# A two-block transformer kernel on one core: the products of the modulation weights leave the four column groups of the array, and those of the second half are split into high and low parts

## The chip, the cores and the metric

The kernel runs on one core of a Trainium2 chip. The metric is the device time of one execution in microseconds (us).

## The reference, cut to what matters

Two transformer blocks are computed on 256 tokens of width 1024. The diff touches only the start of the first block, where two conditioning vectors, `c` (for the tokens `x`) and `c_ctx` (for the context), are turned into six modulation vectors each:

```python
mod = (silu(c) @ w_mod + b_mod).reshape(bsz, N_MOD, D_MODEL)   # w_mod: 1024 x 6144, float32
mc = (silu(c_ctx) @ w_mod + b_mod).reshape(N_MOD, D_MODEL)
hc = modulate(rmsnorm(ctx, g_mix), mc[0], mc[1])               # h * (1 + scale) + shift
h = modulate(rmsnorm(x, g_mix), mod[:, 0], mod[:, 1])
mix_x = token_mixers(h @ w_in, ..., s_ctx_f, s_ctx_b)          # w_in: 1024 x 5632
x = x + mod[:, 2] * mix_x
h2 = modulate(rmsnorm(x, g_ffn), mod[:, 3], mod[:, 4])
x = x + mod[:, 5] * swiglu(h2, w_up, w_down)
```

The rest is a gated linear attention, a gating unit, five more FFNs and two attentions in the second block. None of it is changed.

## The kernel before

**Five programs.** Each engine has a program written out by hand (`pe_program`, `act_program`, `dve_program`, `pool_program`, `sp_program`). They are tied by semaphores: `sig(...)` names an event, `at(...)` is what a wait for it needs. Each engine runs its instructions in the order written, so what stands behind a waiting instruction waits too. PSUM's eight banks are handed out in turn (`BANK`).

**Weights.** `weight_plan()` lists every weight chunk in the order of use. `sp_program` issues one DMA for each entry (L2388) into one of ten 8 KB slots, entry j once the chunk ten places before it has been used. A `win` entry is 128 x 1024 (512 KB). Matmuls in full precision are too slow, so a chunk is split: ACT copies it to an fp32r tile WH (`split` in `act_program`, L1082), DVE subtracts that from the original (`split` in `dve_program`, L1628) and puts the difference WL over it, and PE adds three products, high x high, low x high and high x low (L375 to L377, L407 to L409, L735 to L737). `split_to(kind, i)` calls `split` up to five entries past the chunk named.

**Modulation chunks.** `w_mod` comes in 24 chunks of 256 columns, 1 MB each (128 x 2048). Eight (4 to 7, then 0 to 3; tiles MC) are loaded first of all and used by `mod_first`, before the first projection. The other 16 (8 to 23) are plan entries between the `win` chunks of the later projections, two or one for each pair of `win` entries, and are used by `mods`. All 24 are fp32 and not split (a `mod` entry is passed over by `split`). The stationary operand is SILC, the silu of the two vectors: columns 0 and 1 of 32, the others zero. `mod_chunk` puts the products of the eight 128-row parts k in turn into four groups of 32 columns of the array, and so into partitions 0, 32, 64 and 96 of the bank (L476); an fp32 matmul shows as two instructions in the trace. DVE copies the rows out (`mod_rows`, L1671), and with one more product against a 0/1 column (C_SEL) PE adds the four partial rows and turns them into columns (L465), or for the two gates into a row on all partitions (L461). DVE adds the bias (L1662) or the gate row (L1660).

**The order around it.** PE: chunks 4, 5, 6, the sums of squares of x (L442), 7, their spread (L431), 0, 1, the sums of ctx (behind POOL's additions, L2345), 2, spread, 3; then the first projections (`by_k_step`, L407 to L409), which need the modulated input of step k. DVE in the same time: rows copied, the modulated inputs (L1692, L1701), and between chunks 2 and 3 `split(1)`. Later, between the projections, PE runs `vb_chunk(1)`, `mods(8)`, `mods(9)`, `plain("OG", 0, 10)`, `gla_scores(0)` (L545, L553), `mods(10, 11)`, `gla_states(0)` (L569), `plain("OG", 1, 11)`, `gla_out(0)` (L589, L591), `mods(12)`, `mods(13)`, `plain("UU", 0, 12)`, and so on; from `mods(16)` to `mods(23)` one chunk goes with one projection pair (`plain`, 48 matmuls). ACT and DVE have their parts of the linear attention (L1219 to L1227, L1819 to L1836, L1852) in the same order, between their splits.

Of the kernel before, what the change touches and what calls it, by code (L numbers as in the profile page):

```python
# [12 lines left out]
P = 128  # L13
# [11 lines left out]

MW = 448

PARTS = {"up": 4, "sbv": 4, "mla": 4, "mod": 1, "down": 1, "wo": 1, "sbo": 1, "mlao": 1}


C_ID, C_ONE, C_TRI, C_NEG, C_INV, C_SGN, C_SEL, C_END = 0, 128, 256, 384, 512, 513, 514, 516
# [4 lines left out]
def weight_plan():  # L36

    plan = [("win", i, 1024) for i in range(20)]
    nxt = 8
    for i in range(10, 22):  # L40
        n = 2 if i < 14 else 1
        plan += [("mod", nxt + z, 2048) for z in range(n)]
        nxt += n
        plan += [("win", 2 * i + z, 1024) for z in range(2)]
    plan += [("wpa", i, 1024) for i in range(4)] + [("wpb", i, 1024) for i in range(4)]
    plan += [("wo", i, 1024) for i in range(8)]
    for v in range(7):
        if v == 2:
            plan += [("sbv", i, 1024) for i in range(8)]
            plan += [("sbqk", i, 1024) for i in range(16)]  # L50
            plan += [("sbo", i, 1024) for i in range(8)]
        elif v == 5:
            plan += [("mla", i, 2 * MW) for i in range(4)]
            plan += [("mlakv", i, 1024) for i in range(2)]
            plan += [("mlaq", i, 1024) for i in range(4)]
            plan += [("mlao", i, 1024) for i in range(8)]
        else:
            plan += [("up", UP * FFN[v] + i, 1024) for i in range(UP)]
            plan += [("down", FT * FFN[v] + i, 1024) for i in range(FT)]
    return plan  # L60
# [76 lines left out]
def build(nc, a, out):  # L137
# [3 lines left out]
    with ctx:  # L141
        base = [nc.sbuf_base]

        def at_(name, shape, off, dt=F32):
            return nc.alloc_sbuf_tensor_at(name, shape, dt, offset=off)

        def fixed(name, cols, dt=F32, shape=None):
            off = (base[0] + 31) // 32 * 32
            base[0] = off + cols * 4
            return at_(name, shape or [P, cols], off, dt)  # L150
# [3 lines left out]

        CST = fixed("CST", C_END)
        SM = fixed("SM", S_END)
        silc_at = (base[0] + 31) // 32 * 32
        SILC = fixed("SILC", 256, shape=[P, 8, 32])
        MOD = fixed("MOD", 96, shape=[P, 48, 2])
        VEC = fixed("VEC", 64)  # L160
        LBV = fixed("LBV", 48)

        STA = at_("STA", [P, 16, 8], silc_at)
        RP = fixed("RP", 16, shape=[P, 8, 2])
        x_at = (base[0] + 31) // 32 * 32
        X = fixed("X", 2048, shape=[P, 2, 1024])
# [36 lines left out]
        EPSV = VEC[:, 60:61]  # L203
        PIV = VEC[:, 61:62]
        EPS4 = VEC[:, 62:63]
        RAW2 = [at_(f"RAW2_{i}", [P, 2048], slot_at + 8192 * i) for i in range(SLOTS)]

        FIRST = (4, 5, 6, 7, 0, 1, 2, 3)
        MC = {i: at_(f"MC{i}", [P, 2048], slot_at + 8192 * z) for z, i in enumerate(FIRST)}
        XC = ph("XC", 80, [P, KD, T])  # L210
        MR = Ring([at_(f"MR{i}", [P, T], tmp_at + 9216 + 1024 * i) for i in range(2)])
        ROW = ph("ROW", 72, [P, 3, 512])
        WST = ph("WST", 78, [P, 4, P])
        HH = ph("HH", 0, [P, KD, T], F32R)
# [157 lines left out]
        def pe_program(pe, e):  # L372
# [79 lines left out]
            def mods_finish():  # L452

                while rows:
                    i = rows.pop(0)
                    b, empty = bank(("modt", i), ("mod", i))
                    pe.wait_ge(*at("mr", i))
                    pe.wait_ge(*empty)
                    mr = MR.of(("mr", i))
                    if i // 4 in (2, 5):  # L460
                        m = e.matmul(b[:, 0:T], CST[:, C_SEL:C_SEL + 1].to_broadcast([P, P]), mr[:, :],  # L461
                                     start=True, stop=True)
                    else:
                        for t in range(2):
                            m = e.matmul(b[:, 2 * t:2 * t + 2], mr[:, t * P:(t + 1) * P],  # L465
                                         CST[:, C_SEL:C_SEL + 2], start=True, stop=True)
                    m.then_inc(*sig("modt", i))

            def mod_chunk(i, w, come):

                b, empty = bank(("modp", i), ("mr", i))
                pe.wait_ge(*come)
                pe.wait_ge(*empty)
                for k in range(KD):
                    p0 = k % 4 * 32
                    m = e.matmul(b[p0:p0 + 32, 0:T], SILC[:, k, :], w[:, k * T:(k + 1) * T], start=(k < 4),  # L476
                                 stop=(k >= 4), skip_group_check=True)
                m.then_inc(*sig("modp", i))
                mods_finish()
                rows.append(i)  # L480

            def mod_first(i):
                mod_chunk(i, MC[i], (s_mod[i], 16))

            def mods(*chunks):
                for i in chunks:
                    j = chunk["mod", i]
                    mod_chunk(i, RAW2[slot[j]], (s_raw[slot[j]], 16 * (j // SLOTS + 1)))
                    used[j] = ("modp", i)


            pe.wait_ge(*CONST)
            pe.wait_ge(*at("act", "silc"))
            mod_first(4)
            mod_first(5)
            mod_first(6)
# [573 lines left out]
        def act_program(ac, e):  # L1070
            cursor = [0]

            def split(last):

                while cursor[0] <= min(last, len(plan) - 1):
                    j = cursor[0]
                    if plan[j][0] == "mod":
                        cursor[0] += 1
                        continue
                    s, c = slot[j], plan[j][2]  # L1080
                    ac.wait_ge(s_raw[s], 16 * (j // SLOTS + 1))
                    e.activation(WH[s][:, 0:c], RAW[s][:, 0:c], ACT.Copy).then_inc(*sig("hi", j))  # L1082
                    cursor[0] += 1

            def split_to(kind, i):

                split(chunk[kind, i if kind == "mod" else 2 * i + 1] + 5)

            def rows_in(n):

# [33 lines left out]

            ac.wait_ge(*at("dve", "eps"))
            ac.wait_ge(*CONST)
            c2 = SM[:, S_CC:S_CC + 16].rearrange("p (k c) -> p k c", c=2)
            e.activation(SILC[:, :, 0:2], c2, ACT.Silu).then_inc(*sig("act", "silc"))
            e.preload_act_table_set("sqrt_and_others")
            rows_in(0)  # L1130
            for k in range(KD):
# [484 lines left out]
        def dve_program(dv, e):  # L1616
            cursor = [0]

            def split(last):

                while cursor[0] <= min(last, len(plan) - 1):
                    j = cursor[0]
                    if plan[j][0] == "mod":
                        cursor[0] += 1
                        continue
                    s, c = slot[j], plan[j][2]
                    dv.wait_ge(*at("hi", j))
                    e.tensor_tensor(WL[s][:, 0:c], RAW[s][:, 0:c], WH[s][:, 0:c].bitcast(F32),  # L1628
                                    ALU.subtract).then_inc(*sig("lo", j))
                    cursor[0] += 1  # L1630

            def split_to(kind, i):

                split(chunk[kind, i if kind == "mod" else 2 * i + 1] + 5)

            def gather(nm, k):

# [27 lines left out]

            def mod_rows(i):
                mods_finish()
                mr, before = MR.take(("mr", i), ("modt", i))
                dv.wait_ge(*at("modp", i))
                dv.wait_ge(*after(before))  # L1670
                e.tensor_copy(mr[:, :], BANK.of(("modp", i))[:, 0:T]).then_inc(*sig("mr", i))  # L1671
                rows.append(i)

            def mods(*chunks):
# [29 lines left out]

            e.memset(EPSV, EPS)
            e.memset(EPS4, 4 * EPS)
            e.memset(PIV, 1.5707963267948966)
            e.memset(SILC[:, :, :], 0.0).then_inc(*sig("dve", "eps"))
            dv.wait_ge(*CONST)
            mod_rows(4)  # L1710
            for k in range(1, 7):
                gather("nx", k)
# [658 lines left out]
        def sp_program(sp, e):  # L2371
            e.dma_start(SM[:, :], a["small"]).then_inc(s_const, 16)
            e.dma_start(CST[:, :], a["cst"]).then_inc(s_const, 16)
            for z, i in enumerate(FIRST):
                if z == 1:
                    e.dma_start(XF[:, :, :], a["xf"]).then_inc(s_xf, 16)
                if z == 4:
                    e.dma_start(XC[:, :, :], a["ctx"]).then_inc(s_ctx, 16)
                e.dma_start(MC[i][:, :], a["mod"][i]).then_inc(s_mod[i], 16)
            for j, (kind, i, cols) in enumerate(plan):  # L2380
                if j >= SLOTS:
                    sp.wait_ge(*at(*used[j - SLOTS]))
                elif j >= 2:
                    sp.wait_ge(*at("modp", FIRST[j - 2]))
                n = PARTS.get(kind, 2)
                src = a[kind][i // n][:, i % n * cols:(i % n + 1) * cols]
                dst = RAW2[slot[j]] if kind == "mod" else RAW[slot[j]]
                e.dma_start(dst[:, 0:cols], src).then_inc(s_raw[slot[j]], 16)  # L2388
            for h in range(2):
                sp.wait_ge(*at("x", 7, h, 1))  # L2390
                e.dma_start(out[:, h, :], X[:, h, :]).then_inc(s_out, 16)
            sp.wait_ge(s_out, 32)
# [115 lines left out]
```

## Time and profile before

| what | value |
|---|---|
| median of 3 runs | 1565.52 us (1564.78 to 1566.25) |
| the profiled execution | 1565.52 us, span 1564.3 us |
| PE busy | 1489.1 us, 95% |
| DVE busy | 859.3 us, 55% |
| ACT busy | 756.3 us, 48% |
| mean granted clock of PE | 0.969 of full |
| DMA | 267.34 MB, mean 171 GB/s |

PE is TensorE's matmuls, PEld its weight loads, DVE is VectorE, ACT ScalarE, POOL GpSimd, SP the engine that issues the DMAs. Times in the trace count from the start of the span.

### The profile page before, as it was taken

Reading aid. Unit: us, or ns where it says so; the run is one execution under the profiler, and the core shown is the slowest. Engines: PE = TensorE matmul, PEld = TensorE weight load, DVE = VectorE, ACT = ScalarE, POOL = GpSimd, SP = SyncE. Lnnn points to the kernel's source line nnn. Section 1 sums busy time; section 2 is a strip of 40 time slices with the busy share of each in tenths; the row PEclk is TensorE's granted clock in tenths of the full one; section 3 lists DMA queues with packets and bytes.
Section 4 is the critical chain, followed back from the end, with each engine's and each line's share of the span. In section 5 each row is a group of like instructions: output and inputs, shape, how many; then the busy total and the mean of one; then the engine's idle time right before and its main releaser. Section 6 shows DMA issues by size and latency. Waiting matters only on the chain.

```text
span 1564.3 us, 19718 instructions
## 1 busy us (share of the span) xinstructions
PE 1489.1 (95%) x8114; PEld 1249.2 (80%) x8114; DVE 859.3 (55%) x1185; ACT 756.3 (48%) x1088; POOL 27.0 (2%) x78
## 2 busy tenths in 40 slices
PE   6998999998999999999999899999999989899998
PEld 3997878886888878888788688887888878778886
DVE  2627553677555475554545655556555455665553
ACT  3424224444455355544556554545455466555542
POOL 1000000000000000000012000000000000000000
PEclk8899788999999999999999999999999989999999
DMA  9226454544555555556532455555555542335552
GB/s 382 98 82 258 160 176 155 209 142 153 185 181 189 189 177 184 186 186 195 189 119 98 151 187 184 182 193 174 185 187 185 187 160 81 108 126 183 189 187 95
DMA packets 69930, 267.34 MB, mean 171 GB/s; under 512 B 7760, under 2 KB 8016, under 8 KB 66384
## 3 DMA queue, kind: packets, MB, share of 16 engines
q1 hardware_dynamic: 67680, 259.13, 49.8%
q10 hardware_dynamic: 2160, 6.95, 1.3%
q8 instruction: 64, 1.05, 0.3%
q14 instruction: 26, 0.21, 0.1%
HBM read 265.00 MB, written 1.05 MB: 170 GB/s over the span
## 4 chain that ended last, share of the span: by engine, by line
PE 85%; DVE 7%; ACT 5%; issue 2%; DMA 1%; POOL 0%; ACTq 0%; SPq 0%; POOLq 0%; DVEq 0%
PE PS L719 21%; PE PS L735 13%; PE PS L737 13%; PE PS L736 13%; PE PS L375 4%; PE PS L376 4%; PE PS L377 4%; DVE WL L1628 2%; ACT WH L1082 2%; PE PS L703 2%; PE PS L591 1%; PE PS L589 1%; PE PS L407 1%; PE PS L409 1%; PE PS L408 1%
## 5 line engine op out<-in xcount | busy, mean ns | idle before, releaser
L1628 DVE TENSOR_TENSOR WL<-RAW,WH 128x1024 fp32r<-128x1024 f32 (+1 forms) x440 | 532.1, 1221 | 350.8 <-ACT WH L1082 350.3
L1082 ACT ACTIVATE WH<-RAW 128x1024 fp32r<-128x1024 f32 (+1 forms) x440 | 453.6, 1054 | 288.1 <-DMA RAW<-in_up 164.5
L735 PE MATMUL PS<-WH,XH 128*128 128x512 f32 (+1 forms) x928 | 385.1, 415 | 28.0 <-DVE WL L1628 15.0
L737 PE MATMUL PS<-WH,XL 128*128 128x512 f32 (+1 forms) x928 | 364.8, 393 | 0.0
L736 PE MATMUL PS<-WL,XH 128*128 128x512 f32 (+1 forms) x928 | 363.5, 392 | 0.0
L735 PEld LDWEIGHTS PS<-WH,XH 128*128 128x128 f32 x928 | 175.9, 190 | 82.3 <-DVE WL L1628 19.8
L737 PEld LDWEIGHTS PS<-WH,XL 128*128 128x128 f32 x928 | 175.3, 189 | 38.1
L736 PEld LDWEIGHTS PS<-WL,XH 128*128 128x128 f32 x928 | 176.6, 190 | 28.1
L719 PE MATMUL PS<-WH,GH 128*128 128x512 f32 x440 | 137.4, 393 | 0.0
L719 PE MATMUL PS<-WH,GL 128*128 128x512 f32 x440 | 135.7, 390 | 0.0
L719 PE MATMUL PS<-WL,GH 128*128 128x512 f32 x440 | 135.7, 390 | 0.0
L719 PEld LDWEIGHTS PS<-WH,GL 128*128 128x128 f32 x440 | 82.6, 188 | 17.4
L719 PEld LDWEIGHTS PS<-WL,GH 128*128 128x128 f32 x440 | 82.6, 188 | 17.4
L719 PEld LDWEIGHTS PS<-WH,GH 128*128 128x128 f32 x440 | 81.2, 188 | 17.2
L2098 DVE SCALAR_TENSOR_TENSOR GG<-PS,RP,SL 128x256 f32<-128x256 f32 x88 | 42.5, 483 | 89.5 <-ACT SL L1380 89.5
L1387 ACT ACTIVATE GH<-PS 128x256 fp32r<-128x256 f32 x110 | 42.4, 385 | 94.6 <-PE PS L703 94.6
L375 PE MATMUL PS<-HH,WH 128*128 128x256 f32 x224 | 67.4, 301 | 0.0
L376 PE MATMUL PS<-HL,WH 128*128 128x256 f32 x224 | 66.0, 294 | 0.0
L377 PE MATMUL PS<-HH,WL 128*128 128x256 f32 x224 | 65.8, 294 | 0.0
L703 PE MATMUL PS<-CST,GG 128*128 128x128 f32 x220 | 59.0, 272 | 0.0
L1380 ACT ACTIVATE SL<-PS,RP 128x256 f32<-128x256 f32 x88 | 41.8, 475 | 28.4 <-PE PS L737 28.4
L375 PEld LDWEIGHTS PS<-HH,WH 128*128 128x128 f32 x224 | 45.7, 204 | 3.5 <-issue 3.3
(353 smaller groups left out, 1910.6 us busy)
## 6 DMA issues: line engine op xcount, KB each, us to landing
RAW<-in_up SPq DMA_DIRECT2D x220, 512.0 KB, 4.6
RAW<-in_down SPq DMA_DIRECT2D x110, 512.0 KB, 3.3
RAW<-in_win SPq DMA_DIRECT2D x44, 512.0 KB, 6.3
RAW<-in_mod SPq DMA_DIRECT2D x16, 1024.0 KB, 6.9
MC<-in_mod SPq DMA_DIRECT2D x8, 1024.0 KB, 17.0
RAW<-in_sbqk SPq DMA_DIRECT2D x16, 512.0 KB, 4.7
GROW<-in_grow ACTq DMA_DIRECT2D x9, 512.0 KB, 4.7
RAW<-in_wo SPq DMA_DIRECT2D x8, 512.0 KB, 4.1
```

Of the source, the lines that this page charges most:

```text
L375: e.matmul(out_, lh, rh, start=first, stop=False)
L376: e.matmul(out_, lh, rl, start=False, stop=False)
L377: return e.matmul(out_, ll, rh, start=False, stop=last)
L703: m = e.transpose(o_[:, y * P:(y + 1) * P], gg[:, y * P:(y + 1) * P], IDN)
L719: m = e.matmul(b2[n][:, :], l, r[:, n * 512:(n + 1) * 512], start=(first and z == 0), stop=(last and z == 2), skip_group_check=True)
L735: e.matmul(o_[:, 0:n], l, w[:, s], start=(k == 0), stop=False, skip_group_check=True)
L736: e.matmul(o_[:, 0:n], l, wl[:, s], start=False, stop=False, skip_group_check=True)
L737: m = e.matmul(o_[:, 0:n], ll, w[:, s], start=False, stop=(k == KD - 1), skip_group_check=True)
L1082: e.activation(WH[s][:, 0:c], RAW[s][:, 0:c], ACT.Copy).then_inc(*sig("hi", j))
L1387: e.activation(GH[:, 2 * j:2 * j + 2, h * P:(h + 1) * P], two(BANK.of(("gt", v, j, h))[:, 0:T]), ACT.Copy).then_inc(*sig("gh", v, j, h))
L1628: e.tensor_tensor(WL[s][:, 0:c], RAW[s][:, 0:c], WH[s][:, 0:c].bitcast(F32), ALU.subtract).then_inc(*sig("lo", j))
L2098: m = e.scalar_tensor_tensor(gg[:, :], u, RP[:, v, h:h + 1], sl[:, :], ALU.mult, ALU.mult)
```

## The change

- Of the 24 modulation chunks all are now accumulated over the eight parts k in one place of the array and the same rows of PSUM. The first eight stay fp32, with a stationary operand of two columns (`mod_first`).
- The other 16 become two plan entries of 512 KB each, which ACT and DVE split as all others. The silu is split too (SILH: high in two columns, low in two more), so a matmul has four stationary columns and gives four rows; for each k there is one with the high and one with the low part of the weights.
- The rows copied out and the matmuls that turn them are 2 or 4 partitions instead of 128; C_SEL is filled accordingly.
- SILC is no longer padded with zeros; the copy and the subtraction that make SILH are new, and PE's first matmul waits for the latter.

```diff
-PARTS = {"up": 4, "sbv": 4, "mla": 4, "mod": 1, "down": 1, "wo": 1, "sbo": 1, "mlao": 1}
+PARTS = {"up": 4, "sbv": 4, "mla": 4, "down": 1, "wo": 1, "sbo": 1, "mlao": 1}
...
-        plan += [("mod", nxt + z, 2048) for z in range(n)]
+        plan += [("mod", 2 * nxt + z, 1024) for z in range(2 * n)]
...
-        SILC = fixed("SILC", 256, shape=[P, 8, 32])
+        SILC = fixed("SILC", 16)
+        SILH = fixed("SILH", 32, F32R, [P, 8, 4])
...
-        MR = Ring([at_(f"MR{i}", [P, T], tmp_at + 9216 + 1024 * i) for i in range(2)])
+        MR = Ring([at_(f"MR{i}", [4, T], tmp_at + 9216 + 1024 * i) for i in range(2)])
...
+                    nr = 4 if i >= 8 else 2
                     mr = MR.of(("mr", i))
                     if i // 4 in (2, 5):
-                        m = e.matmul(b[:, 0:T], CST[:, C_SEL:C_SEL + 1].to_broadcast([P, P]), mr[:, :],
+                        m = e.matmul(b[:, 0:T], CST[0:nr, C_SEL:C_SEL + 1].to_broadcast([nr, P]), mr[0:nr, :],
                                      start=True, stop=True)
                     else:
                         for t in range(2):
-                            m = e.matmul(b[:, 2 * t:2 * t + 2], mr[:, t * P:(t + 1) * P],
-                                         CST[:, C_SEL:C_SEL + 2], start=True, stop=True)
+                            m = e.matmul(b[:, 2 * t:2 * t + 2], mr[0:nr, t * P:(t + 1) * P],
+                                         CST[0:nr, C_SEL:C_SEL + 2], start=True, stop=True)
...
-            def mod_chunk(i, w, come):
-
+            def mod_first(i):
                 b, empty = bank(("modp", i), ("mr", i))
-                pe.wait_ge(*come)
+                pe.wait_ge(s_mod[i], 16)
                 pe.wait_ge(*empty)
                 for k in range(KD):
-                    p0 = k % 4 * 32
-                    m = e.matmul(b[p0:p0 + 32, 0:T], SILC[:, k, :], w[:, k * T:(k + 1) * T], start=(k < 4),
-                                 stop=(k >= 4), skip_group_check=True)
+                    m = e.matmul(b[0:2, 0:T], SILC[:, 2 * k:2 * k + 2], MC[i][:, k * 256:k * 256 + 256],
+                                 start=(k == 0), stop=(k == KD - 1))
                 m.then_inc(*sig("modp", i))
                 mods_finish()
                 rows.append(i)
 
-            def mod_first(i):
-                mod_chunk(i, MC[i], (s_mod[i], 16))
-
             def mods(*chunks):
                 for i in chunks:
-                    j = chunk["mod", i]
-                    mod_chunk(i, RAW2[slot[j]], (s_raw[slot[j]], 16 * (j // SLOTS + 1)))
-                    used[j] = ("modp", i)
+                    b, empty = bank(("modp", i), ("mr", i))
+                    pe.wait_ge(*empty)
+                    for k in range(KD):
+                        w, wl, split = weights("mod", 2 * i + k // 4)
+                        pe.wait_ge(*split)
+                        c = slice(k % 4 * 256, k % 4 * 256 + 256)
+                        e.matmul(b[0:4, 0:T], SILH[:, k, :], w[:, c], start=(k == 0), stop=False)
+                        m = e.matmul(b[0:4, 0:T], SILH[:, k, :], wl[:, c], start=False, stop=(k == KD - 1))
+                    m.then_inc(*sig("modp", i))
+                    used[chunk["mod", 2 * i]] = used[chunk["mod", 2 * i + 1]] = ("modp", i)
+                    mods_finish()
+                    rows.append(i)
...
-            pe.wait_ge(*at("act", "silc"))
+            pe.wait_ge(*at("dve", "silc low"))
...
-                    if plan[j][0] == "mod":
-                        cursor[0] += 1
-                        continue
...
-            e.activation(SILC[:, :, 0:2], c2, ACT.Silu).then_inc(*sig("act", "silc"))
+            e.activation(SILC[:, :], SM[:, S_CC:S_CC + 16], ACT.Silu).then_inc(*sig("act", "silc"))
+            c2 = SILC[:, :].rearrange("p (k c) -> p k c", c=2)
+            ac.wait_ge(*at("act", "silc"))
+            e.activation(SILH[:, :, 0:2], c2, ACT.Copy).then_inc(*sig("act", "silc high"))
...
-                e.tensor_copy(mr[:, :], BANK.of(("modp", i))[:, 0:T]).then_inc(*sig("mr", i))
+                e.tensor_copy(mr[0:nr, :], BANK.of(("modp", i))[0:nr, 0:T]).then_inc(*sig("mr", i))
...
-            e.memset(PIV, 1.5707963267948966)
-            e.memset(SILC[:, :, :], 0.0).then_inc(*sig("dve", "eps"))
+            e.memset(PIV, 1.5707963267948966).then_inc(*sig("dve", "eps"))
             dv.wait_ge(*CONST)
+            dv.wait_ge(*at("act", "silc high"))
+            e.tensor_tensor(SILH[:, :, 2:4], SILC[:, :].rearrange("p (k c) -> p k c", c=2),
+                            SILH[:, :, 0:2].bitcast(F32), ALU.subtract).then_inc(*sig("dve", "silc low"))
...
-                dst = RAW2[slot[j]] if kind == "mod" else RAW[slot[j]]
-                e.dma_start(dst[:, 0:cols], src).then_inc(s_raw[slot[j]], 16)
+                e.dma_start(RAW[slot[j]][:, 0:cols], src).then_inc(s_raw[slot[j]], 16)
...
-    cst[:, C_SEL:C_SEL + 2] = np.tile(np.eye(32, 2), (4, 1))
+    cst[0:4, C_SEL:C_SEL + 2] = np.tile(np.eye(2), (2, 1))
```

## Rows read from the trace of the kernel before

**Rows 1.** The page: busy us, share, instructions; split groups: busy, mean ns | idle before.

```profile
PE 1489.1 (95%) x8114; PEld 1249.2 (80%) x8114; DVE 859.3 (55%) x1185; ACT 756.3 (48%) x1088; POOL 27.0 (2%) x78
...
L1628 DVE TENSOR_TENSOR WL<-RAW,WH 128x1024 fp32r<-128x1024 f32 (+1 forms) x440 | 532.1, 1221 | 350.8 <-ACT WH L1082 350.3
L1082 ACT ACTIVATE WH<-RAW 128x1024 fp32r<-128x1024 f32 (+1 forms) x440 | 453.6, 1054 | 288.1 <-DMA RAW<-in_up 164.5
```

**Rows 2.** Windows: length, busy of PE, PEld, DVE, ACT, POOL, clock, DMA share, GB/s.

```profile
20.00:40.00 20.00, 18.04 (x123) 11.64 (x122) 7.89 (x22) 7.78 (x18) 4.35 (x6) 0.78 1.01 414
...
60.00:80.00 20.00, 20.00 (x169) 20.00 (x168) 8.00 (x14) 6.51 (x9) 0.00 (x0) 1.00 0.31 106
...
160.00:180.00 20.00, 19.58 (x194) 16.90 (x193) 16.16 (x31) 7.25 (x11) 2.65 (x2) 0.98 0.53 187
...
220.00:240.00 20.00, 20.00 (x95) 16.51 (x88) 3.98 (x6) 1.98 (x3) 0.00 (x0) 0.64 0.30 106
```

**Rows 3.** Order of time, 7 to 46 us: start, length, instructions [idle before <- releaser].

```profile
13.90 1.94 PE L476 MATMUL PS<-MC,SILC 128*32 128x256 f32 x16 [4.56 <-DMA MC<-in_mod]
...
27.91 1.07 PE L476 MATMUL PS<-MC,SILC 128*32 128x256 f32 x16
...
31.41 1.01 PE L442 MATMUL PS<-CST,ACC 128*128 128x1 f32 x4 [1.88 <-POOL ACC L2345]
...
39.19 2.36 DVE L1628 TENSOR_TENSOR WL<-RAW,WH 128x1024 fp32r<-128x1024 f32 x2 [0.73 <-ACT WH L1082]
...
41.54 0.42 DVE L1671 COPY MR<-PS 128x256 f32<-128x256 f32 x1
...
42.01 1.02 PE L465 MATMUL PS<-CST,MR 128*128 128x2 f32 x4 [2.06 <-DVE MR L1671]
...
43.67 0.41 PE L407 MATMUL PS<-HH,WH 128*128 128x256 f32 x1
43.88 0.41 PE L408 MATMUL PS<-HL,WH 128*128 128x256 f32 x1
...
45.55 0.58 PE L407 MATMUL PS<-HH,WH 128*128 128x256 f32 x1 [1.03 <-DVE WL L1628]
```

**Rows 4.** PE in order of time at the joints between 156 and 288 us.

```profile
156.38 0.70 PE L461 MATMUL PS<-MR,CST 128*128 128x256 f32 x2 [3.63 <-DVE MR L1671]
...
255.28 2.62 PE L633 MATMUL PS<-CST,SG 128*128 128x1 f32 x16 [2.23 <-ACT SG L1269]
...
286.82 1.07 PE L476 MATMUL PS<-RAW,SILC 128*32 128x256 f32 x16
287.82 0.39 PE L375 MATMUL PS<-HH,WH 128*128 128x256 f32 x1
```

**Rows 5.** Line L476: least, median and greatest ns; first and last start.

```profile
L476 PEld LDWEIGHTS PS<-RAW,SILC x256: 106/110/177, 150.8 to 302.0; 128*32 128x32 f32 x128
...
L476 PE MATMUL PS<-MC,SILC x128: 379/634/637, 7.4 to 38.4; 128*32 128x256 f32 x128
```

**Rows 6.** Windows around the changes of the clock, columns as in rows 2.

```profile
30.00:32.00 2.00, 0.59 (x3) 0.60 (x4) 2.00 (x4) 0.91 (x3) 1.21 (x2) 0.77 0.98 395
...
48.00:52.00 4.00, 4.00 (x23) 4.00 (x22) 3.62 (x11) 1.53 (x4) 0.00 (x0) 0.56 0.00 0
```

**Rows 7.** PE in order of time: 32 fp32 instructions of 128 columns.

```profile
141.40 3.74 PE L602 MATMUL PS<-VTC,Kc 128*128 128x128 f32 x32
144.89 0.36 PE L375 MATMUL PS<-WH,HH 128*128 128x256 f32 x1
```

**Rows 8.** PE in order of time: fp32r matmuls of a projection.

```profile
288.16 0.28 PE L377 MATMUL PS<-HH,WL 128*128 128x256 f32 x1
288.28 0.28 PE L375 MATMUL PS<-HH,WH 128*128 128x256 f32 x1
```

**Rows 9.** The chain that ended last, inside gla_out, before and after the clock falls.

```profile
180.00 0.36 PE PS L591 x2
...
186.43 0.62 PE PS L591 x2
```

More of the change, by code:

```diff
@@ L156, in build @@
         SM = fixed("SM", S_END)
-        silc_at = (base[0] + 31) // 32 * 32
-        SILC = fixed("SILC", 256, shape=[P, 8, 32])
+        SILC = fixed("SILC", 16)
+        SILH = fixed("SILH", 32, F32R, [P, 8, 4])
         MOD = fixed("MOD", 96, shape=[P, 48, 2])
@@ L161, in build @@
         LBV = fixed("LBV", 48)
-        STA = at_("STA", [P, 16, 8], silc_at)
+        STA = fixed("STA", 128, shape=[P, 16, 8])
         RP = fixed("RP", 16, shape=[P, 8, 2])
@@ L205, in build @@
         EPS4 = VEC[:, 62:63]
-        RAW2 = [at_(f"RAW2_{i}", [P, 2048], slot_at + 8192 * i) for i in range(SLOTS)]
         FIRST = (4, 5, 6, 7, 0, 1, 2, 3)
@@ L1085, in split_to @@
             def split_to(kind, i):
-                split(chunk[kind, i if kind == "mod" else 2 * i + 1] + 5)
+                split(chunk[kind, 2 * i + 1] + 5)
             def rows_in(n):
@@ L1126, in act_program @@
             ac.wait_ge(*CONST)
-            c2 = SM[:, S_CC:S_CC + 16].rearrange("p (k c) -> p k c", c=2)
-            e.activation(SILC[:, :, 0:2], c2, ACT.Silu).then_inc(*sig("act", "silc"))
+            e.activation(SILC[:, :], SM[:, S_CC:S_CC + 16], ACT.Silu).then_inc(*sig("act", "silc"))
+            c2 = SILC[:, :].rearrange("p (k c) -> p k c", c=2)
+            ac.wait_ge(*at("act", "silc"))
+            e.activation(SILH[:, :, 0:2], c2, ACT.Copy).then_inc(*sig("act", "silc high"))
             e.preload_act_table_set("sqrt_and_others")
@@ L1622, in split @@
                     j = cursor[0]
-                    if plan[j][0] == "mod":
-                        cursor[0] += 1
-                        continue
                     s, c = slot[j], plan[j][2]
@@ L1632, in split_to @@
             def split_to(kind, i):
-                split(chunk[kind, i if kind == "mod" else 2 * i + 1] + 5)
+                split(chunk[kind, 2 * i + 1] + 5)
             def gather(nm, k):
@@ L1667, in mod_rows @@
                 mods_finish()
+                nr = 4 if i >= 8 else 2
                 mr, before = MR.take(("mr", i), ("modt", i))
```

## The prediction

> **What bounds the kernel now.** I read the page's first lines, then the windows by 20 us over the part that the diff touches (up to 330 us), then the order of time in that part on PE and on DVE, and last the chain that ended last. PE is busy 95% of the span, DVE 55%, ACT 48% [rows 1]. The rest of the kernel (FFNs, attention) has no line of the diff in it, so its time should stand, and the question is two stretches.
>
> The first is 0 to 60 us [rows 2]: eight 1 MB chunks of the modulation weights come in while the DMA engines are full, and PE is not: it takes 1.94 us for a chunk (16 instructions), first waits for the second chunk until 13.90, and later for POOL's sums until 31.41 [rows 3]. Behind the last chunk DVE takes two splits first (39.19, 2.36 us), copies the chunk's rows at 41.54, PE turns them at 42.01, and the big matmuls start behind that [rows 3]. The stretch ends with PE back to back (20 of 20 us in 60 to 80 [rows 2]), so what is lost before 60 is not won back.
>
> The second is 140 to 310 us, where 16 more chunks lie between the input projections. PE is busy 16 to 20 us of every 20 and sets the pace, DVE 4 to 16 (two of nine windows shown [rows 2]), except at a few joints at which PE waits for a chain through ACT and DVE: 3.63 us before 156.38, 2.23 before 255.28 [rows 4], and two shorter ones near 200 and 284. A chunk costs PE 1.00 us there (286.82 to the next matmul at 287.82) [rows 4]; with its projection it makes a group of 7.4 us.
>
> **The clock.** In the first stretch the instructions of a chunk last 634 ns at the median, and 379 at the least, as in the second [rows 5]: the lower level (1.2 GHz) and the upper (2.4). The rows' granted clock reads 1.00 up to 28 us, but that of the durations was half until shortly before 27.91, where a chunk takes 1.07 us [rows 3]; it falls inside 30 to 32 (0.77), where PE is busy only 0.59 of 2 us, and comes back inside 48 to 52 (0.56), after PE had run without a gap from 45.55 [rows 3, 6].
>
> **Part 1, the eight first chunks (L476).** Now four column groups of the array work at once: 16 instructions in 1.00 us at the upper clock. Afterwards all 16 write the same two output rows, one after the other. The price of one: 32 fp32 instructions of 128 columns take 3.49 us up to the next matmul (141.40 to 144.89), 0.109 us each [rows 7]; 256 columns are 0.218, a chunk 3.5 us at the upper clock, and 7.0 at the lower. I take loads of the weights as hidden (two columns instead of 32); if each showed its 110 ns [rows 5], a chunk would cost 1.8 us more, and that is the upper bound.
> The Trainium skill, TensorEngine Tiling, section "Performance Considerations", says that a stationary operand of up to 32 columns can run fourfold; this change takes that away. The trace shows 3.5-fold (3.5 against 1.00); by the page's four a chunk would come to 4.0, and eight chunks to 4 us more than in my sum.
>
> Which clock holds? With chunks of 3.5 to 7 us without a gap PE is denser than now, and dense runs are what preceded both rises above. So: chunk 4 runs 7.41 to about 12.5 (clock rises inside it), chunk 5 waits for its data as now (13.9) and starts low again, to 19.2; from there each chunk takes 3.5, and the row turns (L465), the two sums (L442) and the two spreads (L431) between them take about half of what they take at the lower clock (a row turn 1.02, half a sum 1.01 [rows 3]). That gives 23, 28, 33, 37, 42 and 46.9 for the end of the last chunk. DVE's split(1) is done by then, so its copy follows at once, at 46.9 against 41.54 [rows 3]: 5.4 late. Of this the big matmuls, which now run at half clock until 51.5, get back some 2.7 because they would start at the upper clock (12 matmuls of a k step take 1.44 us instead of 2.56). Some of the low clock may return in the wait for DVE's next split. I take **+4 us** (2 to 9).
> If the clock stays low, the eight chunks cost (7.0 - 1.94) x 8 = 40 us, of which idle PE time of now (4.6 us before 13.90, 1.9 before 31.41, 2.1 before 42.01 [rows 3]) takes back 8.5: **+32**.
>
> **Part 2, the sixteen chunks in mods().** Each now has 16 fp32r matmuls of 256 columns in one place. The row for such a one is the projection's: one starts every 0.120 us at the upper clock [rows 8] and every 0.21 at the lower (43.67, 43.88) [rows 3]. 16 x 0.120 = 1.9 us against 1.00: +0.9 a chunk, +14.7 for 16 (unrounded: 1.92 - 1.00). From the lower clock: 3.4 against 1.94.
>
> **Part 3, their splits.** Each chunk is now two slots, each with an ACT copy (1054 ns) and a DVE subtraction (1221) [rows 1]: 32 of each, +34 us ACT and +39 us DVE. In the windows DVE has 4 to 16 of 20 us in use, and PE waits for it only at the joints. split() looks five slots ahead, so a chunk's two halves are split one group before they are used; in a group of 8.3 us DVE has then 4 splits (4.7) and 0.6. I walked the orders of the three engines through:
> - 150 to 157: at vb_chunk(1) one more split stands ahead of ACT's exponentials, and the copy of row 8 comes at 157.0 instead of 155.91. PE fills this wait with its longer chunks. +1.1.
> - to 169.13: eleven splits instead of four of plan entries from 20 on (counted from the split_to calls), seven more of 1.2 us, of which idle DVE time takes most. The shorter idle PE gap saves its half-clock stretch (157.4 to 160.8, 1.6 us). The delay at 169.13 comes to +2.6, and PE's own +3.6 of chunks 8 to 11 is inside it.
> - 178 to 196 is gla_out, where PE alone is busy, so DVE's debt (5.3) is paid there. Two chunks at 195.6: +1.5 for the one at the low clock; at 199.66 the delay is +4.0.
> - around 206 to 211, again splits ahead of QI and PE's two chunks: +5.8; chunk 16: +6.9 at 219.73.
> - 252 to 255: chunk 17 (+0.9) and one split ahead of the square for L633 (+1.0): +8.8. The chunk at 257.83 runs low: +10.3. Two more and one more wait before 284.40: +12.7; the last three: **+15.4**. I take +15.5.
> Bounds: PE's term alone with every second one hidden, +9; and all DVE splits exposed, +39.
>
> **Part 4, small things.** The row turns (L465, L461) now contract over 2 or 4 rows instead of 128, so each is a third shape between two others. Changes of shape have a row: L589 and L591 alternate between 64 and 128 rows, 4 instructions of 64 columns in 0.73 us [rows 9], where 4 x 0.055 (half of 0.109) is work: about 0.25 us for each change. 24 such changes would be 6 us if none were hidden, and 0 if the load hides them; the shapes change at 287.82 now, and the matmul behind comes 0.22 instead of 0.12 later [rows 4, 8], so I take 0.1 each, 16 to 24 of them: **+2**. The memset (0.27 us), the silu and the two small operations on 16 columns stand before the first chunk's data (7.4) and cost nothing; without that cover they would cost under 1 us. The 32 DMAs of 512 KB instead of 16 of 1 MB bring the same bytes; DMA is busy 0.30 to 0.53 there [rows 2] and lands well ahead of the use: 0. Without that cover one would cost its own landing, about 5 us in the wait.
>
> **Sum.** 4 + 15.5 + 2 = 21.5. The profiled execution took 1565.52 us (span 1564.3), which is also the median: **1587 us**.
>
> **Rivals.**
> - B, the clock stays low through the first stretch: then 32 + 15.5 + 2 = 49.5, 1615. For it: from 13.90 to 27 PE was hardly idle and yet low [rows 3, 5]. Against it: of that time the short row turns and sums took a good third, and those don't grow, while a chunk's own matmuls will run for 3.5 to 7 us without a gap, as they did before the rise at 48 to 52 [rows 6].
>   The Trainium skill, TensorE: Matmul & The Clock Gate ("What's actually happening"), has the throttle released by activity. By it A's 1587 stands and B is less likely; the rise before 27.91 agrees, the 13 us before it do not plainly.
> - C, the splits don't fit: DVE becomes the bound between 140 and 310 us. 66% of the 39 us exposed instead of the few joints gives 26 + 4 + 2 = 32, 1598; all of it 1611. For it: DVE has 16 of 20 us in use in 160 to 180; against: 4 in 220 to 240 [rows 2].
> - D, not slower: the denser PE keeps the upper clock everywhere. Held low are now 42.9 to 51.5 (4.3 us to gain), 157.4 to 160.8 (1.6), 181.3 to 195.7 in gla_out, where a pair takes 0.62 instead of 0.36 [rows 9] (6.0), the second gla_out (4.9) and some 12 us behind it and after 256 (6): 22.8, just the loss. It decides only if nearly all of it comes, above all in gla_out, whose instructions are not changed.
>
> **How the numbers follow.** A 0.54, B 0.30, C 0.11, D 0.03, others 0.02. A's own range is 1577 to 1596 (first stretch +2 to +9, second +9 to +18, shapes 0 to 6). With B and C the range is 1577 to 1617. Over 0.2% (3 us, about what a measurement of this kernel can tell from no change) slower in A, B, C: 0.96; same 0.02, faster 0.02.
>
> **What would show it.** L476's line for mod_first gone to a new one with 16 instructions in about 3.5 us; the copy of chunk 3's rows at about 47 (A) or 74 (B); the mods' matmuls 16 in 1.9 us; the last row turn, with the last chunk, some 19 to 22 later; 472 splits on each of ACT and DVE; PE's share in 140 to 310 near 98%. I am wrong if weight loads of narrow operands are not hidden, if the clock does otherwise, or if PE waits for WL in mods().

## The result and the profile after

| | before | after |
|---|---|---|
| median | 1565.28 us (4 runs, 1564.78 to 1566.25) | 1590.16 us (4 runs, 1583.37 to 1591.66) |
| ratio, 95% interval | | 1.015 [1.012, 1.0179] |
| profiled execution, its span | 1565.52, 1564.3 us | 1583.72, 1582.1 us |

The change costs 24.9 us between the medians; 1587 was forecast. The profiled execution of after is one of the faster ones, 18.2 us over that of before; where the other 6.7 us lie is the first experiment's question.

The page of after, and two of its groups of instructions (they answer to [rows 1]):

```profile
PE 1515.6 (96%) x8114; PEld 1264.2 (80%) x8114; DVE 893.7 (56%) x1217; ACT 785.4 (50%) x1121; POOL 27.3 (2%) x78
...
L1627 DVE TENSOR_TENSOR WL<-RAW,WH 128x1024 fp32r<-128x1024 f32 x472 | 568.3, 1220 | 347.9 <-ACT WH L1082 347.4
L1082 ACT ACTIVATE WH<-RAW 128x1024 fp32r<-128x1024 f32 x472 | 483.7, 1054 | 289.4 <-DMA RAW<-in_up 169.7
```

PE issues as many instructions as before and is 26.5 us longer busy. DVE and ACT have 32 more splits each, at the old duration.

The first stretch, order of time on PE and DVE (start, length, and in brackets the idle time before and its releaser), for [rows 3]:

```profile
13.22 3.61 PE L473 MATMUL PS<-MC,SILC 128*2 128x256 f32 x16 [0.28 <-DMA MC<-in_mod]
...
40.92 3.62 PE L473 MATMUL PS<-MC,SILC 128*2 128x256 f32 x16
...
43.45 2.36 DVE L1627 TENSOR_TENSOR WL<-RAW,WH 128x1024 fp32r<-128x1024 f32 x2 [0.73 <-ACT WH L1082]
...
44.47 0.60 PE L464 MATMUL PS<-CST,MR 2*128 2x2 f32 x4
...
45.80 0.40 DVE L1671 COPY MR<-PS 2x256 f32<-2x256 f32 x1
...
46.26 0.60 PE L464 MATMUL PS<-CST,MR 2*128 2x2 f32 x4 [1.19 <-DVE MR L1671]
...
49.80 0.58 PE L405 MATMUL PS<-HH,WH 128*128 128x256 f32 x1 [2.03 <-DVE WL L1627]
```

A chunk takes 3.55 us (40.92 to 44.47, the start of the next instruction) where it took 1.86 at the lower clock, counted in the same way (13.90 to 15.76), and 1.00 at the upper [rows 4]. The wait for a second chunk's data is 0.28 instead of 4.56 us: PE comes 3.6 us later, and in this execution the data came 0.7 us sooner. The last chunk ends at 44.5, its copy waits 1.3 us for DVE's splits, and the turn stands at 46.26 against 42.01.

The clock there, windows for [rows 6]:

```profile
20.00:40.00 20.00, 20.00 (x108) 10.04 (x105) 4.54 (x16) 4.58 (x13) 4.35 (x6) 1.00 1.01 413
...
46.00:50.00 4.00, 1.71 (x11) 1.49 (x12) 3.43 (x8) 2.80 (x4) 0.00 (x0) 0.87 0.33 110
50.00:54.00 4.00, 4.00 (x19) 4.00 (x20) 3.68 (x9) 1.28 (x3) 0.00 (x0) 0.50 0.02 4
```

PE has no idle time from 20 to 40 us and keeps the upper level; then it idles for 1.19 us before 46.26 and for 2.03 before 49.80, and behind the second wait it runs at the lower.

The second stretch, joints on PE for [rows 4, 8]:

```profile
162.28 1.22 PE L460 MATMUL PS<-MR,CST 4*128 4x256 f32 x2 [2.64 <-DVE MR L1671]
...
211.07 0.60 PE L464 MATMUL PS<-CST,MR 4*128 4x2 f32 x4
...
217.54 0.60 PE L464 MATMUL PS<-CST,MR 4*128 4x2 f32 x4
218.07 1.15 PE L548 MATMUL PS<-QI,KI 128*64 128x64 f32 x32
...
223.83 0.60 PE L464 MATMUL PS<-CST,MR 4*128 4x2 f32 x4
224.37 2.05 PE L572 MATMUL PS<-VTX,KT 64*128 64x128 f32 x24
...
269.75 2.59 PE L636 MATMUL PS<-CST,SG 128*128 128x1 f32 x16 [2.99 <-ACT SG L1271]
...
301.60 0.69 PE L460 MATMUL PS<-MR,CST 4*128 4x256 f32 x2 [0.85 <-DVE MR L1671]
...
312.45 0.28 PE L487 MATMUL PS<-WH,SILH 128*4 128x256 f32 x1
...
314.33 0.28 PE L373 MATMUL PS<-HH,WH 128*128 128x256 f32 x1
...
320.17 0.69 PE L460 MATMUL PS<-MR,CST 4*128 4x256 f32 x2
...
328.51 0.69 PE L460 MATMUL PS<-MR,CST 4*128 4x256 f32 x2
```

The same instructions before, for comparison, order of time on PE:

```profile
205.96 0.50 PE L465 MATMUL PS<-CST,MR 128*128 128x2 f32 x4
206.40 1.15 PE L545 MATMUL PS<-QI,KI 128*64 128x64 f32 x32
...
210.94 0.61 PE L465 MATMUL PS<-CST,MR 128*128 128x2 f32 x4 [0.50 <-DVE MR L1671]
211.47 1.71 PE L569 MATMUL PS<-VTX,KT 64*128 64x128 f32 x21
...
284.40 0.70 PE L461 MATMUL PS<-MR,CST 128*128 128x256 f32 x2 [0.68 <-DVE MR L1671]
...
301.05 0.59 PE L461 MATMUL PS<-MR,CST 128*128 128x256 f32 x2
...
308.43 0.59 PE L461 MATMUL PS<-MR,CST 128*128 128x256 f32 x2
```

After is behind by 4.3 us at the first product with HCH (63.31; 59.05 before), 4.9 at 136.94, 5.9 at 162.28, 12.9 at 223.83, 14.5 at 269.75, 17.2 at 301.60 and 20.1 at the last row turn, 328.51. So 4.3 to 4.9 us come from the first stretch and 15.2 to 15.8 from the second. One profile of each kernel gives such a reading only so well: in five kernels whose first stretch is that of before, HCH stands between 58.28 and 59.05. A group in the second stretch (a chunk, its projection and a row turn) takes 8.34 us (320.17 to 328.51) against 7.38 (301.05 to 308.43), with no wait of PE in it. Of the 0.96 more, the chunk has 0.88 (1.88 us from 312.45 to 314.33, against 1.00) and the row turn 0.10. Behind the last row turn no line is changed; that tail takes 1253.6 us, and 1255.9 before.

### The profile page after: what moved, and what is told of

Same layout as the page of the kernel before. It is cut to its first block, busy times and chain, and to the rows that moved or that the text cites. A ratio compares the mean times of both kernels' runs of the same rounds, so it can differ in the third digit from the quotient of the medians.

```text
span 1582.1 us, 19799 instructions
## 1 busy us (share of the span) xinstructions
PE 1515.6 (96%) x8114; PEld 1264.2 (80%) x8114; DVE 893.7 (56%) x1217; ACT 785.4 (50%) x1121; POOL 27.3 (2%) x78
## 4 chain that ended last, share of the span: by engine, by line
PE 86%; DVE 7%; ACT 4%; issue 1%; DMA 1%; ACTq 0%; SPq 0%; POOL 0%; DVEq 0%
PE PS L722 21%; PE PS L738 13%; PE PS L740 13%; PE PS L739 13%; PE PS L373 4%; PE PS L374 4%; PE PS L375 4%; DVE WL L1627 2%; PE PS L706 2%; ACT WH L1082 1%; PE PS L473 1%; PE PS L594 1%; PE PS L592 1%; PE PS L405 1%; PE PS L406 1%
## 5 line engine op out<-in xcount | busy, mean ns | idle before, releaser
L1627 DVE TENSOR_TENSOR WL<-RAW,WH 128x1024 fp32r<-128x1024 f32 x472 | 568.3, 1220 | 347.9 <-ACT WH L1082 347.4
L1082 ACT ACTIVATE WH<-RAW 128x1024 fp32r<-128x1024 f32 x472 | 483.7, 1054 | 289.4 <-DMA RAW<-in_up 169.7
L738 PEld LDWEIGHTS PS<-WH,XH 128*128 128x128 f32 x928 | 176.1, 190 | 80.3 <-DVE XL L2055 17.2
```

The costliest lines, as they stand in the source:

```text
L738: e.matmul(o_[:, 0:n], l, w[:, s], start=(k == 0), stop=False, skip_group_check=True)
```

## The experiments

Each ran beside the kernel before on the same chip; its ratio goes by those runs. "Last turn" is the start of the last row turn, 308.43 us before.

**1. The changed kernel once more.** No edit; the question was the scatter of after's runs.

> The changed kernel again, nothing altered. Its five runs so far lie at two levels, 1583.4 to 1583.7 and 1589.8 to 1591.7 us, and the upper ones have a lower mean granted clock (0.968 to 0.970 against 0.973). Theory 1: the levels are the clock of one stretch, some 13 us more at half rate, and a profile at the upper level shows it, most likely in the first 60 us, where the clock rises and falls. Then the times fall on the same two levels again. Rival: the chip that ran them; then all the times here lie at one level.

1584.78 us (1582.92 to 1590.93), before 1561.76 (17 runs, 1557.16 to 1565.64), ratio 1.0157 [1.0133, 1.0181]. The first stretch is the same (HCH 63.20), the last turn stands at 327.60, within 1 us of after's, and the tail took 1256.7 us, 3.1 more than in the first profile. Its four times are 1582.9, 1583.7, 1585.9 and 1590.9 us, the last at a clock of 0.969 and the others at 0.973 or 0.974. That rules out the rival (one level) and doesn't decide theory 1, as 1585.9 lies between the levels. Neither profiled execution was a long one, so where a run of 1590 us loses its time isn't shown. What the profiles do show is how far code that the change doesn't touch scatters. The widest pair are the profiles of experiments 3 and 4: the 200 us that begin 900 us behind the last turn, first experiment 3, then 4 (windows, columns as in rows 2):

```profile
1224.09:1424.09 200.00, 185.26 (x964) 158.23 (x963) 111.25 (x166) 110.32 (x186) 0.00 (x0) 0.95 0.40 130
```

```profile
1218.87:1418.87 200.00, 185.28 (x995) 157.68 (x994) 114.60 (x170) 112.05 (x189) 0.00 (x0) 0.98 0.42 136
```

Same code, the same 185.3 us of busy PE, but 964 against 995 instructions, at a clock of 0.95 against 0.98. The two tails took 1260.8 and 1251.0 us. By these two a kernel's profiled span can be 5 us off either way, and the place of a change is better read at the last turn than at the end.

**2. The first eight chunks alone.** Part 1 of the change; mods() as before.

```diff
-                mod_chunk(i, MC[i], (s_mod[i], 16))
...
+                for k in range(KD):
+                    m = e.matmul(b[0:2, 0:T], SILC[:, k, 0:2], MC[i][:, k * T:(k + 1) * T],
+                                 start=(k == 0), stop=(k == KD - 1))
...
-                e.tensor_copy(mr[:, :], BANK.of(("modp", i))[:, 0:T]).then_inc(*sig("mr", i))
+                nr = P if i >= 8 else 2
+                e.tensor_copy(mr[0:nr, :], BANK.of(("modp", i))[0:nr, 0:T]).then_inc(*sig("mr", i))
```

> Part 1 alone: the eight first chunks in one place of the array with two stationary columns, the other 16 as before. The profile of the changed kernel is 4.9 us late at 136.9 us. So +5 us (1570) if the clock rises as in that profile; +12 if the upper level of the changed kernel comes from here; +32 by rival B (clock low through the stretch).

1566.13 us (12 runs, 1561.59 to 1573.57), ratio 1.0033 [1.0016, 1.0049]: +5 us by the ratio, against +4 in the sum. In the profile (PE, order of time) the delay is 3.9 at HCH (62.95), 3.6 at the first row turn, 2.0 at the turn that stood at 199.66, and 0.5 at the last turn:

```profile
160.00 1.12 PE L461 MATMUL PS<-MR,CST 128*128 128x256 f32 x2 [3.63 <-DVE MR L1680]
...
201.62 0.61 PE L465 MATMUL PS<-CST,MR 128*128 128x2 f32 x4 [0.41 <-DVE MR L1680]
...
308.95 0.59 PE L461 MATMUL PS<-MR,CST 128*128 128x256 f32 x2
```

In this execution the clock fell later inside gla_out (0.77 in 182 to 192, where before had 0.50). The delay shrank by 1.7 us over the first gla_out (3.7 at 181.27) and by 1.5 over the second (2.0 at 221.27, 0.5 at 245.75). The median over all runs, +5, suggests that this doesn't come every time.

**3. mods() alone.** Parts 2 and 3; the first eight chunks as before.

```diff
+                    for k in range(KD):
+                        w, wl, split = weights("mod", 2 * i + k // 4)
+                        e.matmul(b[0:4, 0:T], SILH[:, k, :], w[:, c], start=(k == 0), stop=False)
+                        m = e.matmul(b[0:4, 0:T], SILH[:, k, :], wl[:, c], start=False, stop=(k == KD - 1))
```

> Parts 2 and 3 alone: the 16 later chunks split and in one place, the eight first ones still in four groups. +13 us (1578), what is left of 17.8 in the profile behind 136.9 us. If the parts add up, this and part 1 alone give the changed kernel's time; if the upper level comes from here, this run has two levels and the other one.

1585.07 us (1579.89 to 1586.22), ratio 1.0146 [1.0123, 1.0168]: +23 us, where +13 was expected; the last turn is 15.7 late. Joints on PE:

```profile
157.88 1.21 PE L462 MATMUL PS<-MR,CST 4*128 4x256 f32 x2 [2.64 <-DVE MR L1678]
...
206.63 0.60 PE L466 MATMUL PS<-CST,MR 4*128 4x2 f32 x4
...
265.33 2.59 PE L643 MATMUL PS<-CST,SG 128*128 128x1 f32 x16 [2.99 <-ACT SG L1278]
...
324.09 0.69 PE L462 MATMUL PS<-MR,CST 4*128 4x256 f32 x2
```

The second stretch costs 1.5 us at 157.88, 7.0 at 206.63 (before: 199.66), 10.1 at 265.33 and 15.7 at the last turn; the walk of part 3 had 1.1, 4.0, 8.8 and 15.4. The rest of this kernel's 20.6 us of span is its slow tail, +4.9. By the ratios the two halves make 0.33% + 1.46% = 1.8%; the whole has 1.5% and 1.57%, inside what the two intervals allow (1.4 to 2.2%).

**4. The splits alone.** The 16 chunks are split, but their matmuls stay in four column groups, and only the high part of the weights is multiplied (the product with the low part is left out), so PE has no more to do than before.

```diff
+                        w, _, split = weights("mod", 2 * i + k // 4)
...
+                        p0 = k % 4 * 32
+                        m = e.matmul(b[p0:p0 + 32, 0:T], SILC[:, k, :], w[:, c].bitcast(F32), start=(k < 4),
+                                     stop=(k >= 4), skip_group_check=True)
```

> Part 3 alone: the 16 chunks are two plan entries each and are split by ACT and DVE (32 more splits on each), but the products stay in four groups, as 16 fp32 instructions of about 1.0 us a chunk, on the high part alone (the product with the low part of the weights is left out). By my sum PE's longer matmuls are most of the cost and the splits only show at the joints: +3 to +5 us (1569). Rival C: the splits set the time: +10 or more (1575 and up).

1571.8 us (1569.07 to 1579.18), ratio 1.0077 [1.0053, 1.0101]; by the ratio +12 us, and the last turn is at 318.87, +10.4. That is more than the +3 to +5 expected, and what the text gave to rival C. Joints on PE:

```profile
153.59 0.64 PE L494 MATMUL PS<-WH,SILC 128*32 128x256 f32 x8 [1.46 <-DVE WL L1632]
...
215.25 0.61 PE L465 MATMUL PS<-CST,MR 128*128 128x2 f32 x4 [2.40 <-DVE MR L1675]
...
262.23 3.57 PE L643 MATMUL PS<-CST,SG 128*128 128x1 f32 x16 [3.18 <-ACT SG L1276]
```

PE waits for a split, where it never did in this stretch, and longer for copies that stand behind splits (2.40 us before 215.25, which was 0.50 before 210.94). From 140 us to the last turn its waits for DVE and ACT add up to 15.2 us, against 8.3 before and 6.5 in the whole change (2.64, 2.99 and 0.85); at after's 211.07 and 223.83 it doesn't wait at all. So two costs lie over each other. The splits alone make 10.4 us. The longer chunks weren't run without splits: by their rows they are 16 x 0.88 = 14.1 us of PE, an estimate. Together they make 15.7 in experiment 3, because PE does its longer chunks in the time in which DVE is late: the 8.7 us of waits that are gone (15.2 to 6.5) are about what 14.1 + 10.4 has over 15.7 (8.8).

**5. No split at all.** mods() with fp32 operands and one place: the chunk of part 1, sixteen times.

```diff
+                    for k in range(KD):
+                        m = e.matmul(b[0:2, 0:T], SILC[:, k, 0:2], RAW2[slot[j]][:, k * T:(k + 1) * T],
+                                     start=(k == 0), stop=(k == KD - 1))
```

> The kernel before with only the place changed for the 16 later chunks: fp32, not split, two stationary columns, all in one place; 16 instructions of 0.22 us, 3.5 us a chunk instead of 1.0. If PE sets the pace (my sum), 16 x 2.5 = 40 us less what PE's waits at the joints hide (some 6 us), so +34 us at the last row turn. If the array's place matters little and the splits make the changed kernel slow, it is well below +16. The step from this to the 16 chunks split in one place tells what the split buys for its 39 us of DVE: 1.6 us of PE a chunk.

1601.94 us (1599.89 to 1605.39), ratio 1.0251 [1.023, 1.0273]. The last two turns on PE:

```profile
333.07 0.69 PE L461 MATMUL PS<-MR,CST 2*128 2x256 f32 x2
333.69 3.61 PE L492 MATMUL PS<-RAW,SILC 128*2 128x256 f32 x16
343.18 0.69 PE L461 MATMUL PS<-MR,CST 2*128 2x256 f32 x2
```

A group is 10.11 us, the last turn 34.8 late, as expected (+34); PE's waits from 140 us on are 2.0 us instead of 8.3. Against this form the split saves 19 us at the last turn (15.7 against 34.8); the loss of the change is the loss of the four column groups, and the split makes it smaller.

**6. gla_out in another order.** The prediction's working had seen gla_out run at the lower clock, with its shapes alternating [rows 9]. This kernel is before, with all products of 64 rows first and then all of 128.

```diff
+                for h in range(4):
+                    for n in range(4):
...
+                        e.matmul(b2[n % 2][:, c:c + 64], VTX[p0:p0 + 64, t, h * P:(h + 1) * P],
+                                 SC[p0:p0 + 64, h, t * 64:t * 64 + 64], start=(h == 0 and n < 2), stop=False,
+                                 skip_group_check=True)
                 for h in range(4):
                     for n in range(4):
...
-                        e.matmul(o_, VTX[p0:p0 + 64, t, h * P:(h + 1) * P], SC[p0:p0 + 64, h, t * 64:t * 64 + 64],
-                                 start=True, stop=False)
-                        m = e.matmul(o_, st, QI[:, h, n * 64:n * 64 + 64], start=False, stop=True)
+                        m = e.matmul(b2[n % 2][:, c:c + 64], st, QI[:, h, n * 64:n * 64 + 64], start=False,
+                                     stop=True, skip_group_check=True)
```

> The kernel before with one change outside the diff: in gla_out all products over 64 rows first, then all over 128 rows, instead of in turn (64 instructions each time, same work). It tests the price of 0.25 us for a change of shape that I took from gla_out and that the row turns of the changed kernel didn't show. If a change of shape costs it there, gla_out falls from 0.18 us an instruction to 0.06 to 0.11, that is from 17.5 and 16.3 us to some 7 each, and the clock doesn't fall in them: 15 to 20 us faster. Rival: each of these instructions takes as long whatever stands beside it (its load of 128 weight columns); then no gain.

1536.44 us (1533.94 to 1540.94), ratio 0.9833 [0.9809, 0.9857], 26 us faster than before by the ratio, where 15 to 20 was expected. The first gla_out on PE, order of time:

```profile
177.65 2.00 PE L586 MATMUL PS<-SC,VTX 64*128 64x64 f32 x32
...
182.53 0.83 PE L594 MATMUL PS<-QI,SS 128*128 128x64 f32 x6
183.30 1.93 PE L476 MATMUL PS<-RAW,SILC 128*32 128x256 f32 x32
```

It takes 5.65 us (177.65 to 183.30) instead of 17.5. That is from these two rows of before:

```profile
178.11 0.43 PE L589 MATMUL PS<-SC,VTX 64*128 64x64 f32 x2
...
195.61 3.25 PE L476 MATMUL PS<-RAW,SILC 128*32 128x256 f32 x32
```

Two things change at once. 32 instructions of 64 rows start every 0.06 us and those of 128 rows every 0.11 to 0.13, where two of each took 0.73 us at the upper clock in turn [rows 9]: about 0.19 us for each change of shape. And the clock no longer falls: in the old order PE was busy for all of 182 to 192 and at 0.50. The new order also takes apart two products that add into one place of PSUM; the two instructions of one product do that as well and start 0.06 us apart, so this alone isn't what cost the time. The Trainium skill, TensorEngine Tiling, section "Key Properties", says that a change of the tiling mode drains the engine. The first of the two changes agrees with it, if 64 and 128 rows are two modes, which no run here tests. Which share the new order owes to the shapes and which to the clock isn't separated: at the upper clock the old order would take 11.6 us (32 x 0.363), so about 6 of 11.9 us are the shapes and 6 the clock, by that estimate. The second gla_out gains as well: between the row turns around it lie 12.8 us (210.02 to 222.82) instead of 26.0 (219.30 to 245.26). At the last turn the gain is 24.0 us (284.43).

**7. PE kept busy in the first stretch.** Before, with products of constants in PE's waits there (their results are overwritten).

```diff
+            def filler(o_, n):
+                for _ in range(n):
+                    e.matmul(o_, IDN, CST[:, 0:T], start=True, stop=True, skip_group_check=True)
...
+                        if i == 1 and xh is HH:
+                            filler(b[:, 0:T], 4)
...
+                if nm == "nc":
+                    pe.wait_ge(*empty)
+                    filler(b[:, T:2 * T], 4)
...
+                    if i == 3:
+                        pe.wait_ge(*empty)
+                        filler(b[:, T:2 * T], 6)
```

> The kernel before with fp32 products put into the waits of PE in the first stretch (their results are overwritten): 4 before the sums of ctx, 6 before the last row turn, 4 before the second chunk of the first projection. It tests that density brings the upper clock, as in the changed kernel. If so, the durations from 28 to 51 us are those of the upper clock, the last copy of rows comes about 1.5 us sooner and the first product with HCH some 4 us sooner: -4 us. Rival: the clock falls all the same, or DVE sets the pace there: within 1 us, or slower by the work put in.

1561.86 us (10 runs, 1555.1 to 1570.88), ratio 0.9991 [0.9968, 1.0014]: no gain, where -4 us was expected. In its profile the fillers themselves ran at the lower clock (0.40 us each) and pushed the turn back, from 42.01 to 46.88:

```profile
42.25 4.80 PE L439 MATMUL PS<-CST 128*128 128x256 f32 x12
```

Behind them PE ran at the upper clock (0.12 us a matmul), and from the turn to HCH it took 13.7 us instead of 17.0. So 3.4 of the 4.9 us came back, and HCH is 1.5 late.

**8. Both.** Experiment 6 with the fillers.

> Both together on the kernel before, as a version that may beat both kernels: the sum of the two, -19 to -24 us if both mechanisms hold; if only the order of gla_out does, -15 to -20.

1534.48 us (1533.53 to 1535.55), ratio 0.9817 [0.9801, 0.9834]. It is the fastest here, 29 us below before, and more than both theories had. That the fillers help isn't shown, as 1536.44 is within the scatter of one kernel. In its profile those ahead of the turn ran at the upper clock, and HCH stands at 57.35, 1.3 sooner than in experiment 6:

```profile
38.94 2.84 PE L439 MATMUL PS<-CST 128*128 128x256 f32 x12
```

**9. The change with the new order of gla_out.** The diff of experiment 6 on the kernel after.

> The changed kernel with gla_out in the new order too (all products of 64 rows, then all of 128). Theory 1, the change's loss lies in its longer chunks and its splits and has nothing to do with the clock in gla_out: the loss of 24 us and the gain of 27.6 us simply add, the ratio to the kernel before is 0.996 to 1.000 (about 1561), and it is 23 to 26 us slower than the kernel before in the new order (1536). Theory 2, part of the gain hid in the idle of DVE: with gla_out 12 us shorter DVE has no longer that time to pay the splits' debt, so PE waits for copies and splits at the joints behind it: 1565 to 1575, over 28 us slower than 1536. In the profile the first shows waits of under 1 us before the row turn behind gla_out, the second 3 us or more.

1564.2 us (10 runs, 1556.22 to 1566.25), ratio 0.9991 [0.9969, 1.0014]. The loss and the gain add. Over experiment 6 it is 27.8 us by the medians, each from another chip, and 25 by the two ratios; the first theory had 23 to 26, the second over 28. Joints on PE behind gla_out, and the last turn:

```profile
196.40 0.60 PE L464 MATMUL PS<-CST,MR 4*128 4x2 f32 x4 [0.97 <-DVE MR L1675]
...
203.55 0.60 PE L464 MATMUL PS<-CST,MR 4*128 4x2 f32 x4 [0.61 <-DVE MR L1675]
...
303.94 0.69 PE L460 MATMUL PS<-MR,CST 4*128 4x256 f32 x2
```

No wait over 1 us appears behind gla_out. At the last turn the change costs 19.5 us (303.94; 284.43 in experiment 6), against 20.1 in the old order, so it doesn't depend on the clock inside gla_out.

## Why the prediction was right, and which of its terms were not

The time, 1590.16, is that of A, 3 us above its 1587, and the forecast's 1.4% lies inside the interval of the ratio (1.2 to 1.8%). The two stretches and what each costs were right. That the sum came so near is in part luck: errors cancel inside parts 1 and 3, and 4.8 us of the measured 24.9 are placed nowhere. Two bounds don't follow from their terms: the upper ones, 9 + 18 + 6 = 33, make 1598 and not 1596, and half of part 2's 14.7 is 7, not 9. By steps:

- **Part 1, +4 (2 to 9): right in the sum, with errors that cancel.** Its working gave 5.4 - 2.7 = 2.7, rounded up for the wait behind it. Measured are 4.3 at HCH, 3.9 in experiment 2, and +5 by that kernel's ratio. The chunk of 3.5 us was 3.55 and its loads of weights, 85 ns, stayed hidden. The clock rose sooner than I had it: the second chunk (13.22) already took 3.6 us and not 5.3, so the last chunk ended at 44.5 and not 46.9. "DVE's split(1) is done by then" was wrong: the splits came at 43.45, as ACT's copies ahead of them were late too, and cost the copy 1.3 us. "Get back some 2.7" failed: behind six matmuls PE waited 2.03 us for WL and ran on at the lower clock (0.50 in 50 to 54). From the turn to HCH it took 17.05 us, as before (17.04), so nothing came back; the wait that the text had named as a risk took all of it. The Trainium skill, TensorE: Matmul & The Clock Gate, "What's actually happening", has activity release the throttle. As far as that goes, the upper level through 20 to 40 us, where PE had no gap, agrees; the low clock of rival B didn't appear.
- **Part 2, +0.9 a chunk: right.** 0.88 (1.88 against 1.00).
- **Part 3, the walk: right at its ends, too low between them, and wrong in what makes it.** For the second stretch 15.4 was forecast, and 15.7 came in experiment 3 and about 15.5 in after. Against experiment 3 the walk had 1.1 (1.5), 2.6 at 169.13 (4.4), 4.0 at 199.66 (7.0), 5.8 at 210.94 (8.5), 8.8 (10.1), 12.7 (12.8) and 15.4 (15.7). So it missed 2.7 us up to 210.94 and had 2.4 too many behind it. The walk gave gla_out no cost of its own, and it took 18.3 us in after and in experiment 3 instead of 17.5; the rest of the 2.7 stays open. And I had thought of the splits as small. They cost 10.4 us alone, and the whole is small because PE's longer chunks hide in their waits. Rival C's mechanism exists, but with 10.4 of the 39 us, not 26.
- **Part 4, +2 for the changes of shape in the row turns: right in the price, not in the number.** Where PE didn't wait before it, a turn takes 0.53 us up to the next matmul (217.54 to 218.07) against 0.44 (205.96 to 206.40), and with L460 0.62 against 0.52: 0.1 each, as taken. Against a turn that stood behind a wait it costs nothing more (0.54 from 223.83 against 0.53 from 210.94). Ten turns ahead of the last one had no wait, so the term is 1 us instead of 2. Experiment 3 has only 0.3 over the walk with this term in it, so the walk's end was some 0.7 too high. The 0.19 us for a change of shape in gla_out (experiment 6) doesn't carry over: a turn has two changes and costs 0.1 more. The expectation of experiment 6, that the turns didn't show it, rests on the turn behind the wait.
- **"PE's share in 140 to 310 near 98%": wrong.** It is 163.38 of 170 us, 96%, from 161.73, 95%. The joints at 162.28 and 269.75 still hold 2.64 and 2.99 us.
- **Rival D, a clock that pays the loss back:** 22.8 us lay in low stretches, above all gla_out, but the denser PE of the change didn't raise it (18.3 us against 17.5). A change of gla_out itself did, and more (experiment 6). With it on both kernels the change costs 19.5 us at the last turn, so its loss doesn't hang on that clock (experiment 9).

Of the 24.9 us between the medians the profiles place 20.1; no profile places the rest. The tail scatters by 5 us either way, which would be enough for it, but a run of 1590 us wasn't profiled.

## What to carry to other kernels

Count the array's parallel places before taking them away: a stationary operand of 32 columns in four groups did in 1.00 us what one group does in 3.55 us in fp32 and 1.88 us after a split. When an engine gets more work and its neighbour too, price each alone and then look whether the one's work fills the other's waits: here 14.1 (an estimate) and 10.4 made 15.7. When you compare a short group of instructions, compare one that didn't wait with one that didn't. Read the order of shapes in a run of short matmuls, too: the loop that alternates 64 and 128 rows cost this kernel 26 us, more than the change under study.

## What was unexpected of the hardware

Alternating 64-row and 128-row products took 17.5 us where the same products sorted by shape took 5.65, at a PE that the profile calls 100% busy in both; about half of the difference is the lower clock in which the first ran, by the estimate of experiment 6. And the granted clock of unchanged code, 0.95 in one kernel and 0.98 in another over the same 200 us, moves a span of 1565 us by up to 10 us (tails of 1260.8 and 1251.0).
